# Squares summed on VectorE before the ones product, uneven output chunks, and an earlier start of the up-projection's fills

## The diff under test

In the output stage and the down stage VectorE adds the squares into a tile (`tally`), and one ones product of it and one of the last tile's square make the sum of a chunk. For the second norm VectorE folds eight tiles of squares into two ahead of the ones products, except for the last chunk. The output stage has chunks of 352, 352, 208 and 144 tokens; ScalarE, not VectorE, takes its products out of PSUM. The convolution taps are loaded and turned in its first chunk, not behind its last, and the old x is fetched after that. In the up stage VectorE's memsets, for which ScalarE and through it TensorE's first product wait, come ahead of the mixes, and the mixes are in another order. In the down stage the transposes of the last rows are spread over the products of the first step.

```diff
-    def allocate(self, s):
+    def allocate(self, s, state_rows):
         self.rows = s.sb("tap_rows", [2 * KF, 4, P])
-        self.state_rows = s.sb("state_rows", [16, 2 * D_FF])
+        self.state_rows = state_rows
...
-    def turn(self, pe, K, acc):
-        for g in range(KF):
-            if g >= 2:
-                pe.wait_ge(self.taken, g - 1)
+    def turn(self, pe, K, acc, first, end):
+        for g in range(first, end):
+            if g >= 4:
+                pe.wait_ge(self.taken, g - 3)
             for m in range(2):
-                last = pe.transpose(acc[0:18, g % 2, m * P:(m + 1) * P], self.last_u[:, g * 2 + m, :], K.ident[:, :])
+                last = pe.transpose(acc[0:18, g % 4, m * P:(m + 1) * P], self.last_u[:, g * 2 + m, :], K.ident[:, :])
             last.then_inc(self.turned, 1)
...
+OUT_WIDTHS = (352, 352, 208, 144)
...
-    RING, SQUARES = 4, 3
-    units = [(c, n) for c in range(NCH) for n in range(KD)]
+    RING, SQUARES = 4, 4
+    C = len(OUT_WIDTHS)
+    LAST = C - 1
+    WIDE = max(OUT_WIDTHS)
+    units = [(c, n) for c in range(C) for n in range(KD)]
...
+        tally = s.sb("tally", [P, WIDE])
...
+            return 6 * c + max(0, min(n, 6))
...
+                if n == 1:
+                    taps.load(sp)
...
+            sp.wait_ge(taps.turned, 1)
+            for c in range(C):
                 sp.dma_start(xin[:, :, cols(c)], x_old[:, :, cols(c)]).then_inc(fetched[c], 16)
-            taps.load(sp)
             sp.wait_ge(gained, 32)
-            for c in range(NCH):
+            for c in range(C):
                 sp.wait_ge(added, 2 * c + 2)
                 sp.dma_start(save[0][:, :, cols(c)], x[:, :, cols(c)]).then_inc(save[1], 16)
-                if c == NCH - 1:
-                    sp.wait_ge(product, NCH * KD)
+                if c == LAST - 1:
+                    sp.wait_ge(product, len(units))
...
-            def sums(u):
-                c, n = units[u]
-                pe.wait_ge(squared, u + 1)
-                if n == 0 and c >= 2:
+            def sums(c):
+                power = rest[:, c % 2, 0:width(c)]
+                if c >= 2:
                     pe.wait_ge(rooted, c - 1)
-                pe.matmul(power[c % 2][:, 0:CW], K.ones[:, :], square[:, u % SQUARES, :], start=n == 0, stop=n == KD - 1).then_inc(summed, 1)
+                pe.wait_ge(tallied, tallies(c, KD - 1))
+                pe.matmul(power, K.ones[:, :], tally[:, 0:width(c)], start=True, stop=False)
+                pe.wait_ge(squared, KD * (c + 1))
+                pe.matmul(power, K.ones[:, :], square[:, (KD * c + KD - 1) % SQUARES, 0:width(c)], start=False, stop=True).then_inc(summed, 1)
 
             def sums_new(c):
+                parts = 2 if c < LAST else KD
                 if c >= 1:
                     pe.wait_ge(rooted_new, c)
-                for k in range(KD):
-                    if k % (KD // 2) == 0:
+                if c < LAST:
+                    pe.wait_ge(folded, 2 * c + 2)
+                for k in range(parts):
+                    if c == LAST and k % (KD // 2) == 0:
                         pe.wait_ge(squared_new, 2 * c + k // (KD // 2) + 1)
-                    last = pe.matmul(power_new[:, 0:CW], K.ones[:, :], xin[:, k, cols(c)], start=k == 0, stop=k == KD - 1)
+                    last = pe.matmul(power_new[:, 0:width(c)], K.ones[:, :], xin[:, k, cols(c)], start=k == 0, stop=k == parts - 1)
                 last.then_inc(summed_new, 1)
 
             for u, (c, n) in enumerate(units):
@@ -2063,24 +2090,26 @@
                 if u >= RING:
                     pe.wait_ge(taken, u - RING + 1)
                 for k in range(KD):
-                    last = pe.matmul(acc[:, u % RING, 0:CW], w[n][:, k, :], src[:, k, cols(c)], start=k == 0, stop=k == KD - 1)
+                    last = pe.matmul(acc[:, u % RING, 0:width(c)], w[n][:, k, :], src[:, k, cols(c)], start=k == 0, stop=k == KD - 1)
                 last.then_inc(product, 1)
-                if u >= 1:
-                    sums(u - 1)
-                if c >= 1 and n == 5:
+                if c == 0 and n == 4:
+                    taps.turn(pe, K, rest)
+                if c == 1 and n == 0:
+                    pe.wait_ge(taps.taken, 1)
+                if c >= 1 and n == 0:
+                    sums(c - 1)
+                if c >= 1 and n == 6:
                     sums_new(c - 1)
-            sums(len(units) - 1)
-            pe.wait_ge(taken, len(units))
-            taps.turn(pe, K, acc)
-            sums_new(NCH - 1)
+            sums(LAST)
+            sums_new(LAST)
...
-                act.wait_ge(taken, u + 1)
+                act.wait_ge(product, u + 1)
                 if u >= SQUARES:
-                    act.wait_ge(summed, u - SQUARES + 1)
-                act.activation(square[:, u % SQUARES, :], dst[:, n, cols(c)], ACT.Square).then_inc(squared, 1)
+                    c0, n0 = units[u - SQUARES]
+                    if n0 == KD - 1:
+                        act.wait_ge(summed, c0 + 1)
+                    else:
+                        act.wait_ge(tallied, tallies(c0, max(n0, 1)))
+                act.activation(square[:, u % SQUARES, 0:width(c)], acc[:, u % RING, 0:width(c)], ACT.Square).then_inc(squared, 1)
+                act.activation(dst[:, n, cols(c)], acc[:, u % RING, 0:width(c)], ACT.Copy).then_inc(taken, 1)
+                if c == 0 and n == 5:
+                    taps.take(act, rest)
                 if c >= 1 and n == 1:
                     root(c - 1)
                 if c >= 1 and n == 4:
                     squares_new(c - 1)
-                if c >= 1 and n == 6:
+                if c >= 1 and n == 7:
                     root_new(c - 1)
...
+            def add_square(u):
+                c, n = units[u]
+                dve.wait_ge(squared, u + 1)
+                if n == 1:
+                    if c >= 1:
+                        dve.wait_ge(summed, c)
+                    ins = dve.tensor_tensor(tally[:, 0:width(c)], square[:, (u - 1) % SQUARES, 0:width(c)], square[:, u % SQUARES, 0:width(c)], ALU.add)
+                else:
+                    dve.wait_ge(tallied, tallies(c, n - 1))
+                    ins = dve.tensor_tensor(tally[:, 0:width(c)], tally[:, 0:width(c)], square[:, u % SQUARES, 0:width(c)], ALU.add)
+                ins.then_inc(tallied, 1)
...
+            def fold(c):
+                for i in range(2):
+                    if i == 0:
+                        dve.wait_ge(squared_new, 2 * c + 2)
+                    else:
+                        dve.wait_ge(folded, 2 * c + 1)
+                    n = KD >> (i + 1)
+                    dve.tensor_tensor(xin[:, 0:n, cols(c)], xin[:, 0:n, cols(c)], xin[:, n:2 * n, cols(c)], ALU.add).then_inc(folded, 1)
...
-                dve.wait_ge(product, u + 1)
-                dve.tensor_copy(dst[:, n, cols(c)], acc[:, u % RING, 0:CW]).then_inc(taken, 1)
-                if c == 1 and n == 0:
+                if 1 <= n < KD - 1:
+                    add_square(u)
+                if c == 1 and n == 1:
                     dve.wait_ge(gained, 32)
                 if c >= 1 and n == 2:
                     renew(c - 1)
+                if c >= 1 and n == 5:
+                    fold(c - 1)
                 if c >= 1 and n == 7:
                     norm(c - 1)
-            renew(NCH - 1)
-            norm(NCH - 1)
+            renew(LAST)
+            norm(LAST)
...
-            dve.wait_ge(saved, 16 * NCH)
-            dve.tensor_tensor(t1, t3, b11, ALU.subtract).then_inc(tmade, 1)
-            for u in range(2):
-                dve.wait_ge(w_loaded[0][u], 16)
-            mix_weights(0, 0, 0)
-            dve.wait_ge(tmade, 1)
-            dve.tensor_tensor(t3, t3, b22, ALU.subtract).then_inc(tmade, 1)
-            mix_weights(0, 1, 0)
-            dve.wait_ge(tmade, 2)
-            dve.tensor_tensor(t2, b11, t3, ALU.subtract).then_inc(tmade, 1)
-            mix_weights(0, 2, 0)
-            dve.wait_ge(tmade, 3)
-            dve.tensor_tensor(t4, b21, t2, ALU.subtract).then_inc(tmade, 1)
             for u in range(2):
                 dve.memset(ubuf[u][:, 0:2], 0.0).then_inc(zeroed, 1)
             dve.sem_inc(conved, 1)
             dve.sem_inc(evac, 1)
+            dve.wait_ge(saved, 16 * len(OUT_WIDTHS))
+            dve.tensor_tensor(t1, t3, b11, ALU.subtract).then_inc(tmade, 1)
+            dve.wait_ge(tmade, 1)
+            dve.tensor_tensor(t3, t3, b22, ALU.subtract).then_inc(tmade, 1)
+            for u in range(2):
+                dve.wait_ge(w_loaded[0][u], 16)
+            mix_weights(0, 0, 0)
+            dve.wait_ge(tmade, 2)
+            dve.tensor_tensor(t2, b11, t3, ALU.subtract).then_inc(tmade, 1)
+            mix_weights(0, 1, 0)
+            mix_weights(0, 2, 0)
+            dve.wait_ge(tmade, 3)
+            dve.tensor_tensor(t4, b21, t2, ALU.subtract).then_inc(tmade, 1)
...
-            def sums(m):
-                c, q = STEPS[m]
-                if q == 0 and c >= 1:
```

(177 more changed lines are left out.)

1 line of the change is left out of this document (removed).

## The program it belongs to

```python
def rms_norm(x, g):
    y = x * lax.rsqrt(jnp.mean(x * x, axis=-1, keepdims=True) + NORM_EPS)
    return y * g
...
        xp = xp + rms_norm(op, norm_mix_post[i])      # op = o @ w_out
        hp = rms_norm(xp, norm_ffn_pre[i])
        fp, cp = conv_ffn(hp, ffn_w_up[i], ffn_conv_w[i], ffn_conv_b[i], ffn_w_down[i], ...)
        xp = xp + rms_norm(fp, norm_ffn_post[i])
...
def conv_ffn(h, w_up, conv_w, conv_b, w_down, prev):
    u = h @ w_up
    full = jnp.concatenate([prev, u], axis=1)
    c = conv_b + sum(conv_w[j] * full[:, j:j + T] for j in range(CONV_W))
    gate, val = jnp.split(c, 2, axis=-1)
    y = (jax.nn.gelu(gate, approximate=True) * val) @ w_down
    return y, full[:, full.shape[1] - (CONV_W - 1):]
```

## The kernel as it stood

| | before |
|---|---|
| time, median of 3 | 4913.31 us (4912.76 to 4915.94) |
| span of the profiled execution | 4914.5 us |
| PE busy | 4297.6 us (87%) |
| DVE busy | 2830.5 us (58%) |
| ACT busy | 1090.6 us (22%) |
| output stage of layer 0, first product to last instruction | 1560.0 to 1729.1 us |

### One profiled run, no edit

How to read it: one execution, slowest core, us unless ns; L and a number is a source line. 1 busy time by engine, 2 the same in 40 slices (tenths; PEclk the granted TensorE clock), 3 DMA queues, 4 the chain that set the end, 5 groups by cost and what they waited for, 6 DMA issues and landing times. The chain is left out here.

```text
span 4914.5 us, 82625 instructions
## 1 busy us (share of the span) xinstructions
PE 4297.6 (87%) x32966; PEld 3202.7 (65%) x32966; DVE 2830.5 (58%) x4027; ACT 1090.6 (22%) x2027; POOL 315.6 (6%) x443
## 2 busy tenths in 40 slices
PE   7998889877777989999996999688886879999998
PEld 5565335444434568887995655377784558888897
DVE  3798666289931455555445122479886355555454
ACT  1200555344431112222000011122222012222100
POOL 0000000400044000000000000022220000000000
PEclk9999999899978999999998999799997889999999
DMA  3012000299966011112442231422213211111343
GB/s 101 22 39 63 2 1 1 69 333 353 374 202 185 33 46 43 43 43 61 130 122 80 71 111 65 156 61 59 59 38 155 81 50 43 43 43 34 102 132 123
DMA packets 553336, 463.30 MB, mean 94 GB/s; under 512 B 77346, under 2 KB 472138, under 8 KB 548827
## 3 DMA queue, kind: packets, MB, share of 16 engines
q1 hardware_dynamic: 522210, 409.36, 26.5%
q10 hardware_dynamic: 21088, 32.80, 2.0%
q0 software_dynamic: 9728, 16.80, 1.2%
HBM read 397.01 MB, written 61.71 MB: 93 GB/s over the span
## 5 line engine op out<-in xcount | busy, mean ns | idle before, releaser
L346 PE MATMUL proj_acc<-hT,oT 128*128 128x352 f32 x864 | 258.7, 463 | 6.2 <-SPq L320 6.2
L346 PEld LDWEIGHTS proj_acc<-hT,oT 128*128 128x128 f32 x864 | 165.6, 192 | 99.7 <-SPq L320 7.1
L550 DVE TENSOR_SCALAR_CACHE_REDUCE oT<-scores,proj_cand 128x384 bf16<-128x384 f32 (+1 forms) x186 | 164.4, 943 | 1.1
L2285 ACT ACTIVATE fup_c<-fup_c 128x1072 f32<-128x1072 f32 x44 | 48.3, 1097 | 504.6 <-DVEq L2333 504.6
L3253 POOL TENSOR_TENSOR scan_om<-scan_low,scan_level 128x512 f32<-128x512 f32 x80 | 131.2, 1652 | 391.3 <-PE scan_u L3335 294.4
L1261 DVE MAX8 sstick_best<-vtok 32x8 f32<-32x4100 f32 x32 | 141.1, 4409 | 0.0
L1264 DVE MATCH_REPLACE8 vtok<-sstick_best,vtok 32x4100 f32<-32x4100 f32 x32 | 140.8, 4401 | 0.0
L2485 PE MATMUL fdown_acc<-hidden,h 128*128 128x176 f32 x792 | 124.7, 317 | 9.1 <-SPq L2459 9.1
L2485 PE MATMUL fdown_acc<-hidden,oT 128*128 128x176 f32 x792 | 124.1, 316 | 9.2 <-SPq L2459 9.2
L1174 ACT ACTIVATE sstick_kT<-sstick_tp 128x512 f32<-128x512 f32 x248 | 127.7, 597 | 2.2 <-PE sstick_tp L1067 1.8
L2485 PEld LDWEIGHTS fdown_acc<-hidden,h 128*128 128x128 f32 x792 | 121.6, 193 | 9.5 <-SPq L2459 9.5
(11 more groups left out here) (684 smaller groups left out, 9784.4 us busy)
## 6 DMA issues: line engine op xcount, KB each, us to landing
fup_w<-in_ffn_w_up SPq DMA_DIRECT2D x66, 512.0 KB, 5.0
oT<-in_ffn_w_down SPq DMA_DIRECT2D x48, 704.0 KB, 4.8
h<-in_ffn_w_down SPq DMA_DIRECT2D x48, 704.0 KB, 4.7
scores<-in_cache_sb_k SPq DMA_DIRECT2D x128, 256.0 KB, 6.0
qb<-in_cache_sb_k SPq DMA_DIRECT2D x128, 256.0 KB, 6.1
qi<-in_cache_sb_v SPq DMA_DIRECT2D x128, 256.0 KB, 6.0
ka<-in_cache_sb_v SPq DMA_DIRECT2D x128, 256.0 KB, 6.0
w_up_first<-in_ffn_w_up SPq DMA_DIRECT2D x22, 512.0 KB, 3.9
```

Source lines behind the costliest of these rows:

```text
L346: last = pe.matmul(acc[u][0:m, c, 0:CW], w[u][:, k, 0:m], hT[:, k, c * CW:(c + 1) * CW], start=(k == 0), stop=(k == KD - 1))
L550: self.mark(dve.tensor_scalar(self.junk[:, at:at + (CHOOSING[t] + 1) * P], score, at_least, 0.0, ALU.is_ge, ALU.add, accum_out=self.count[ ...
```

## Measured

Faster: a run takes 1.3% less time than it did.

The changed kernel takes 4849.28 us (median of 4 runs, 4847.66 to 4857.17) against 4914.62 us before (median of 4, measured beside it): a ratio of 0.9868, 95% interval 0.9857 to 0.988. It is faster by 65 us; the forecast was 4811 us, a gain of 102. The profiled execution after is the slowest of its four (4857.17 us), so its trace shows a gain of 60.3 us and not 65.

The account below looks back on a forecast made before the run. TensorE was taken to bound the changed stages while their chunks stream, idling at the seams; 30 us (down), 50 (output) and 22 (up) sum to 102 us, giving 4811 us, 8 in 10 between 4785 and 4840.

Parts of the forecast that it names:

- Up stages, 22 us forecast: Up stages: first product runs beneath the mixes, second starts some 5.5 us after 1730.5 instead of 1749; about 11 us each.
- Down stages, 30 us forecast: Both down stages: fewer ones products, 11 us less each and 7 us where a second norm follows; about 30 us.
- VectorE's additions fit into its idle time: Down stages: VectorE's added additions of squares were to fit into time when it idles; no separate size given.
- 1 us put down: Down stages: 1 us given back for the last addition, within the about 30 us for both stages.
- Output stages, 50 us forecast: Two output stages: 11 - 4 + 7 + 14 - 3 = 25 us each, from fewer ones products and a shorter exposed chain.
- these 3 us: Each output stage: 3 us lost because the second-last chunk's chain falls into a short last chunk and pushes back.
- The turning of the taps: Output stage: moving the turning of the taps takes back 4 of about 11 us gained from fewer ones products.
- The rival of the forecast: Down steps: VectorE pushed ahead of TensorE, some 5 us a step for 24 steps, near 4930 us; slower 0.02 overall.

Follow-up runs that it names:

- The part alone: The kernel before with only the up stage's memsets ahead and new order of mixes: 4892.61 us, ratio 0.9954, 24 us faster than before.

## Looking back

### Why the prediction was right in direction and too large in size

The prediction was 102 us: 50 for the two output stages, 30 for the two down stages, 22 for the up stages. The traces give about 23, 13 and 25, 61 in all. **The kernel gained through fewer ones products (products with a matrix of ones, which sum the squares), shorter work behind the last output product and an earlier start of the up stages, and it lost some 28 us of this again, because additions of squares moved from TensorE to VectorE came last in VectorE's program order where TensorE needed them: TensorE, which bounds these stages, stood still eight times for 2.9 to 3.9 us and then ran at half clock for some microseconds.** With the last addition of each chunk in the down stages given back to a ones product, the kernel took 4826.92 us against 4849.28. With the folds of two chunks in each output stage given back, too (a fold adds eight tiles of squares into two), it took 4820.93 us, 28 us less than the changed kernel and 97 us less than the kernel before.

- **Up stages, 22 us forecast: right.** The claim was that TensorE's first product there runs beneath VectorE's mixes, 11 us per stage. The part alone measured 24 us for two.
- **Down stages, 30 us forecast, 12.6 found (9.6 and 3.0).** The count of products was right: 18 ones products fewer in each, and 12 more in the first. The step that failed is "VectorE's additions fit into its idle time", with 1 us put down for what the last addition gives back. The idle time is real (VectorE is busy 59% of the span), but a chunk's last addition of 0.52 us stands behind the mixes of the next step, and the sum's ones product stands in TensorE's order ahead of the product that the mixes are for. TensorE waited 15.4 us for it in five waits; by the lengths of the products behind four of them the half clock cost another 8 us (for instance 5.21 us where 3.44 is usual). Giving that one addition back shortened the stages by 23.5 us, so that they were 36 us shorter than before the change.
- **Output stages, 50 us forecast, about 23 found** (25.7 and 23.5 us to the up stage's first product, less some 13 each that the up part alone brings). The chunks of 208 and 144 tokens were to shorten the chain of VectorE and ScalarE behind the last product by 14 us and to lose 3 us, since the chain of the chunk before falls into a short chunk. The step that failed is these 3 us. With three chunks of 352 instead, the last product ended 12.5 and 12.9 us earlier, and the stretch from it to the up stage's first product, which holds the chain, was 12.4 and 12.9 us longer. The shortening was nearly as forecast, the loss four times the forecast, and by the traces the uneven chunks brought nothing. The timed medians differ by 8 us in their favour, which is not clear of noise.
- **Where that loss comes from:** for the most part two waits of 3.7 and 3.2 us for the folds in each stage, and 3 us of half clock behind them; with chunks of 352 no fold was waited for. TensorE takes 17.0 and 11.9 us for six output tiles of 208 and 144 columns ahead of the second norm's sum. The chain of the chunk before, which is wider (for 352 columns a reciprocal of 2.35 us, eight scalings, two additions, squares, and two additions of the fold, 2.54 us together), does not fit into that time. Summing those chunks' squares with eight ones products each, more work for TensorE, made the output stages 3.4 and 5.2 us shorter.
- **The turning of the taps, forecast to take back 4 us,** took 3.3 to 3.9 us itself and 1.7 to 2.7 us more in the products behind it, by the low clock. Leaving the 44 state transposes out brought both back.
- **The rival of the forecast,** VectorE ahead of TensorE in all the down steps at 5 us each, did not happen: inside a chunk TensorE waits for the mixes at most 1.3 us at a time, 3.3 us in both down stages. It was right on which engine and wrong on where: only the turns from one chunk to the next cost.

What remains is not settled by these runs: the timed gains of giving back the addition (22 us) and the folds (18 us) came to 28 us together and not to 40, and an output stage or a down stage that no edit touches differs by up to 7 us from trace to trace.

The Trainium skill, "TensorE: Matmul & The Clock Gate", Part 1, describes a gate with two levels, 1.2 and 2.4 GHz, that is released by sustained activity and falls back after idling. The trace agrees: 1.00, then 0.50 behind a wait of 3.83 us. The same page's Part 4, "PE-mode transpose", says that transposes do not count as the engine being busy in the same way. This case agrees for the 44 transposes of 16 rows in nine output stages of ten (0.63 behind them in one, 1.00 without them).

### What to carry to other kernels

Work taken off the bounding engine is free on another engine only if it stands in that engine's order ahead of the work that is needed only later. Look for the last small operation that the sum waits for, and find its place in the order; the engine's share of busy time does not show it. Where the operation cannot come early, leave that last piece on the bounding engine: six products of 0.6 us bought back over 20 us. Here a stall of TensorE of three to four microseconds cost about one and a half times its length (15.4 us of waits and 8 us of low clock in the down stages), since the clock fell behind it. Narrower chunks shorten the tail only as long as the chain of the wider chunk before still fits beneath them.

### What the runs showed of the hardware that was not expected

- A run of 44 narrow transposes (16 rows each, float32, 2.90 us in all) in the middle of a stream without a gap brought TensorE's granted clock down to 0.63 in the 4 us behind it, and the products behind were slower in nine output stages of ten. The 44 wider transposes of the down stage (128 x 18, in groups of up to eight with 11 products between) did not: the clock is 1.00 from 2287 to 2300 us.
- A float32 reciprocal on VectorE took 2.35 us for 352 columns and 1.05 us for 144, where an addition of 352 columns took 0.52 us.
